# Transformer layer on eight cores: the x chunk's four pieces asked for over the step, with the tables between them

### Which function is being tuned?

```python
h = _rmsnorm(x, pre_mix_g[l])              # needs r = rsqrt(mean(x*x)) of each token
proj = h @ w_in[l]                         # 2048 x 5120
q, k, v, gu, gv = jnp.split(proj, splits, axis=-1)
q = _apply_rope(q, cos, sin); k = _apply_rope(k, cos, sin)
attn_out = _diff_attention(q, k, v, lam, lambda_init, subln_g[l])   # 8 heads, two softmax maps each
gmlp_out = _spatial_gating(gelu(gu), gelu(gv), ...)
x = x + _rmsnorm(concat([attn_out, gmlp_out]) @ w_out[l], post_mix_g[l])
h = _rmsnorm(x, pre_ffn_g[l])
x = x + _rmsnorm((silu(h @ w_gate[l]) * (h @ w_up[l])) @ w_down[l], post_ffn_g[l])
```

### Which lines change?

In steps 0 to 12 of the loop of GpSimd, pieces 1, 2 and 3 of the next chunk are each asked for after a wait on the count of finished P V halves: after unit 0, unit 2 and unit 4 of the step. In every step the call that makes the tables now stands behind piece 1, ahead of pieces 2 and 3, where it stood behind piece 3.

```diff
             if n < NSTEP:
                 e.wait_ge(s_pg, chunk_group("V", n - 2, 3) + 1)
                 for j in range(4):
+                    if j and s < 13:
+                        e.wait_ge(s_av, 2 * (8 * s + 2 * j - 1))
                     piece(xbuf[n % 2], xT_d[n % 16], j).then_inc(s_xp[n % 2][j], 16)
-                tables(n)
+                    if j == 1:
+                        tables(n)
             if s == 13:
```

### Where does the old version spend its time?

How to read it: one execution, slowest core, us unless ns; L and a number is a source line. 1 busy time by engine, 2 the same in 40 slices (tenths; PEclk the granted TensorE clock), 3 DMA queues, 4 the chain that set the end, 5 groups by cost and what they waited for, 6 DMA issues and landing times.

```text
span 3162.3 us, 56700 instructions; the slowest of 8 cores (3142.9 to 3162.3 us)
## 1 busy us (share of the span) xinstructions
PE 2917.0 (92%) x20096; PEld 1446.5 (46%) x20096; DVE 1319.6 (42%) x2434; ACT 1360.9 (43%) x1771; POOL 224.8 (7%) x307
## 2 busy tenths in 40 slices
PE   2169799999999999999999999989799999999998
PEld 1024355455545554555555555544344444444443
DVE  4146655555555547534343434365212121211216
ACT  1014566666666666666666666653100000000012
POOL 1000000100110021101010000010000000000000
PEclk9679899999999999999999999999899999999999
DMA  9743256665646681353131313423842626253534
GB/s 198 152 108 90 54 137 125 130 142 127 144 113 139 95 139 26 74 91 75 38 75 38 75 38 64 94 92 137 147 80 40 108 52 107 54 94 67 93 94 160
DMA packets 71720, 308.73 MB, mean 98 GB/s; under 512 B 17440, under 2 KB 17568, under 8 KB 49824
## 3 DMA queue, kind: packets, MB, share of 16 engines
q0 software_dynamic: 31104, 165.95, 32.1%
q1 hardware_dynamic: 40352, 139.17, 14.5%
HBM read 447.92 MB, written 23.10 MB: 149 GB/s over the span
## 4 chain that ended last, share of the span: by engine, by line
PE 83%; DMA 7%; DVE 4%; issue 3%; ACT 2%; another core or an unknown queue 1%; POOL 0%; SPq 0%; DVEq 0%; ACTq 0%; POOLq 0%
PE ps L501 18%; PE ps L352 16%; PE ps L379 13%; PE ps L376 13%; PE ps L520 10%; PE ps L337 8%; DMA r_s<-sm 2%; DMA rows<-x_rows 2%; PE ps L460 2%; PE ps L465 2%; DMA tabr<-w_gu 1%; PE ps L298 1%; PE ps L382 1%; DMA x_s<-oacc 1%
## 5 line engine op out<-in xcount | busy, mean ns | idle before, releaser
L603 ACT ACTIVATE eb<-ps 128x1024 bf16<-128x1024 f32 x1024 | 990.9, 1022 | 300.3 <-PE ps L337 276.3
L850 DVE TENSOR_TENSOR oacc<-ps,oacc 128x387 f32<-128x387 f32 x720 | 326.6, 509 | 655.3 <-PE ps L352 637.1
L352 PE MATMUL ps<-kvb,eb 128*128 128x129 bf16 x8192 | 561.8, 221 | 18.1 <-DVE oacc L850 8.9
L352 PEld LDWEIGHTS ps<-kvb,eb 128*128 128x128 bf16 x8192 | 468.6, 98 | 238.7 <-issue 236.3
L337 PE MATMUL ps<-qt,kvb 64*128 64x512 bf16 x2048 | 315.0, 384 | 15.4 <-ACT eb L603 12.8
L684 ACT ACTIVATE sgt<-ps 128x512 f32<-128x512 f32 x44 | 26.3, 597 | 515.4 <-PE ps L501 515.4
L376 PE MATMUL ps<-xc,rows 128*128 128x512 bf16 x1024 | 241.2, 379 | 0.0
L379 PE MATMUL ps<-wk,xc 128*128 128x512 bf16 x1024 | 241.2, 379 | 0.0
L379 PE MATMUL ps<-wv,xc 128*128 128x512 bf16 x960 | 230.6, 383 | 6.1 <-issue 3.2
L376 PE MATMUL ps<-xc,wk 128*128 128x512 bf16 x960 | 227.6, 380 | 0.0
L550 ACT ACTIVATE krope<-ps 128x512 f32<-128x512 f32 x144 | 85.8, 597 | 238.2 <-PE ps L376 123.2
(11 more groups left out here) (211 smaller groups left out, 2883.8 us busy)
## 6 DMA issues: line engine op xcount, KB each, us to landing
xc<-x_t POOLq DMA_DIRECT2D x128, 512.0 KB, 10.2
rows<-x_rows SPq DMA_DIRECT2D x64, 1024.0 KB, 8.7
oacc<-w_down POOLq DMA_DIRECT2D x8, 2048.0 KB, 23.0
tabr<-w_gu POOLq DMA_DIRECT2D x15, 1024.0 KB, 8.3
krope<-w_gu POOLq DMA_DIRECT2D x15, 1024.0 KB, 8.2
eb<-w_gu POOLq DMA_DIRECT2D x14, 1024.0 KB, 8.1
stage<-cos_s SPq DMA_DIRECT2D x64, 128.0 KB
stage<-sin_s SPq DMA_DIRECT2D x64, 128.0 KB
```

The costliest lines, as they stand in the source:

```text
L352: ins = e.matmul(ps[:, b, c:c + 129], eb[:, B % 2, i, a * 128:(a + 1) * 128], vb[:, s % 2, 2 * half + i, h, 0:129], start=first and a % 3 ...
L603: e.activation(eb[:, B % 2, i, :], ps[:, 2 * i:2 * i + 2, :].rearrange("p a b -> p (a b)"), AF.Exp, scale=0.125).then_inc(s_ex, 1)
L850: e.tensor_tensor(dst, ps[:, 4 + i, 0:w], dst, ALU.add).then_inc(s_oa, 1)
```

### What were the times without the change?

| | us |
|---|---|
| median of three timed runs | 3506.41 (3152.17, 3506.41, 3667.94) |
| profiled execution | 3164.15 |
| its span, slowest core (core 1) | 3162.3 |
| spans of the eight cores | 3142.9 to 3162.3 |
| TensorE busy | 2917.0 (92%) |
| ScalarE busy | 1360.9 (43%) |
| VectorE busy | 1319.6 (42%) |
| GpSimd busy | 224.8 (7%) |
| mean granted TensorE clock of the eight cores | 0.971 to 0.974 |

### Faster or slower?

Run time went up by 2.4%.

The changed kernel took 1.0245 times the kernel before, 95% interval [1.016, 1.033]: slower, by about 77 us on 3,150; the interval leaves open whether by more than 2%. The undisturbed timed runs were 3,203.99, 3,232.89 and 3,245.96 us against 3,150.36 and 3,152.17 us. (The other runs of both kernels took 3,443 to 3,728 us with the cores of one die slower than the rest, in the changed kernel at a granted clock of 0.80 to 0.86, and are left out.)

A forecast was written before the change was run, and what follows sets the result against it. TensorE was taken to bound the first pass, busy 95 to 100 us per 100. Over 14 steps, +14 us and -8 us gave net +6 us on 3,152 to 3,164 us: 3,163 us, 8 in 10 between 3,142 and 3,190.

The forecast's parts named there:

- the tables hold up pieces 2 and 3: In GpSimd's queue pieces 2 and 3 stand behind the tables, both asked for some 43 us into the step.
- late pieces make TensorE wait, +14 us: First-pass x pieces: waits of 1 to 4 us in the tightest steps, mean about 1 us over 14 steps, +14 us.
- Its clock part: Matmuls after a 1 to 4 us wait run at the lower clock; counted within the +14 us, not sized separately.
- less crowding early in the step ... and fewer issue stalls, -8 us: Over 14 steps: less early crowding, shorter way of r to its store, earlier tables, fewer issue stalls; together -8 us.
- The strongest way to the slower side: Pieces 2 and 3 late behind row loads nearly every step, +84 us, 3,240 us; slower by over 2% given 0.09.
- the stops of the kernel before: TensorE's first-pass losses: "issue" 6.5 us in 4 stops, the longest 3.0, and ScalarE 5.0 us in 6.

### Why was the prediction wrong?

The forecast was 3,163 us, a change of well under 2%; measured was 2.45% slower (1.6 to 3.3%), 3,204 to 3,246 us.

**The main cause.** In 13 steps of the first pass SyncE stores 512 values of r (the normalising factor of each token of a chunk), each a 4-byte write of its own, about 14 us into the step. When the stores of the two cores of a pair went out within a few microseconds of each other, with nothing in the transfer engines ahead of them, TensorE, ScalarE, VectorE and SyncE of both cores stood still for 2 to 9 us, mostly 11 to 15 us after the store. In the kernel before, the four pieces of x (1 MB each) asked for at once at the start of the step were still being moved, and on the core looked at the small writes were taken up 3 to 14 us later. The change left two pieces there, through before the store. The numbers: with the change kept whole and the 512 writes replaced by 32 of 64 bytes (r left out), the kernel took 3,139.5 us, 0.6% below the kernel before, and no freeze was left; with that store in the kernel before it took 3,138.0 us. So the whole loss hangs on the small writes. That replacement also lets the stage loads behind the store go out earlier, but three freezes looked at on cores 6 and 7 (at 681, 864 and 980 us) began before either core had issued one.

**Right: the tables hold up pieces 2 and 3.** The prediction said that the two pieces would not be spread but asked for some 43 us into the step. They were, at 44.5 us in the step shown and 43.3 in the median of all steps and cores.

**Wrong in size, with little effect: late pieces make TensorE wait, +14 us.** TensorE of the slowest core never waited for an x piece; over all eight cores there was one such wait, of 0.5 us. The pieces landed 7.8 us after issue in the median, not 11.1. The term was 0 us. Its clock part holds only at times: in the kernel before, core 1, stops of 2.1 us at 620 and 882 us were followed by the lower clock level, and one of 3.0 us at 444 us was not (granted clock 1.00 over the 7 us behind it).

**The step that failed: "less crowding early in the step ... and fewer issue stalls, -8 us".** The prediction took the four x pieces moved at once at the start of the step as a cost to be had back. They were the protection. (The tables did come earlier, 39.9 us into the step instead of 42.6 in the median, and no gain from it can be seen.) Taking the crowding away cost the slowest core 50.8 us of idle TensorE and 23.4 us of matmuls at the lower clock, 74.1 us in steps 0 to 12. The sign of this term was wrong, and it is nearly all of the result. With all four pieces asked for together but a unit later (so that the crowd still meets the store) the kernel took 0.9991 times the time before [0.9973, 1.001]; with the tables moved ahead of pieces 2 and 3 alone, so that two pieces were through before the store, it took 1.0177 times.

**The strongest way to the slower side was named with about the right time and the wrong mechanism.** It said 3,240 us, from late pieces in nearly every step. But with the waits alone, which ask for piece 2 at 18 us, the kernel took 1.0314 times the time before, no less than the full change, and no core waited for a piece. A forecast that lands near a number through a wait that the trace doesn't show isn't borne out by it.

**What could have been read beforehand.** The prediction put the stops of the kernel before down to "issue" and ScalarE and left them there; the same list names VectorE too, 4.4 us in 2. Two cores' lines side by side show them at the same moment on both cores of a pair (444 us on cores 0 and 1, 3.1 and 3.0 us), about 16 us behind each core's store of r. Over all cores 18 of the 42 stops of 0.8 us and more lie 15 to 20 us behind such a store (the rest mostly between 6 and 29), and its 2 KB need 9 to 23 us to land. The Trainium skill, "DMA: Bandwidth & Descriptors", Rules for kernel authors, says that a non-contiguous last dimension becomes one descriptor per element; the trace agrees, with 528 packets of 4 bytes at each store (512 of data, 16 of completion). The same page's Specifications puts transfers under 512 bytes below line rate. 64-byte writes are also under it, yet 32 of them landed in 1.5 us and froze nothing, so here the measurement points to the number of writes or their size far below that bound; the runs don't tell these two apart.

**Left open.** Which part of the chip holds the engines still. The dependence on the partner's store is read from the traces (5.10 us a store at gaps up to 4 us, 0.90 at larger ones; 6.40 and 2.38 with the waits alone), and no run held a pair apart on purpose. Nor do the runs tell whether the x traffic protects by delaying the writes by different times on the two cores or by something else: in the kernel before, writes that did come within 4 us of each other cost 1.48 us a store, still far less than 5.10.

### What carries over to other kernels?

Before moving traffic away from a crowded stretch, look at what the crowd delays: a small, scattered store that waits behind large loads may be doing less harm there than in an empty queue. Give a store of a few KB made of 4-byte pieces a suspicious look when its landing takes 10 us or more, and try first what the kernel gains without it (here 0.6%, and the order of the loads then stops mattering). When TensorE's long waits name another releaser each time, lay all engines, and the neighbouring core, beside each other: if all stop at once, none of the named ones is the cause.

### What did the runs show of the hardware?

- One store of 512 separate 4-byte values took 8.6 to 24 us from its issue to the next instruction that waits for it, while its packets were taken up by the transfer engines within 0.4 us when these were empty (core 6 of the changed kernel); 32 packets of 64 bytes took 1.4 to 3.2 us.
- In a freeze TensorE, ScalarE, VectorE and SyncE all stand (GpSimd had no work in those looked at), SyncE in the middle of an issue included (6.67 us instead of 0.6, its median), with the transfer engines of both cores nearly empty (one packet each from 671 to 686 us). In the clearest cases the two cores of a pair stop within about 1 us of each other (8.1 and 8.4 us at 437 us on cores 6 and 7).
- A freeze costs more than its length: the granted clock fell from 1.00 to a mean of 0.62 over the 7.8 us behind one of 6 us, the 2.4 GHz level giving way to the 1.2 GHz one for part of it.
- The same program on four pairs ended 81 us apart (3,163 to 3,244 us): the pairs whose stores were over 5 us apart after a few steps froze little from then on, and the pairs that froze together stayed together. Which of the two brings the other isn't shown.
